# Halving the 512-element GpSimd operations in the state-space branch of a decoder trunk

## What was changed

Every GpSimd operation on 128 x 512 elements in the loop over layers is replaced by two on 128 x 256: the spread of B and C (8 operations a layer become 16), the last doubling step of each table (12 become 24), and the back rotations (24 become 48). The results are the same element by element. The new operations of a chain are ordered with the same semaphore as the old. TensorE's wait for the spread matrices counts two operations where it counted one.

```diff
--- before.py
+++ after.py
@@ -225,7 +225,7 @@
                  "act_e_out dve_e_out pe_combined split_hi split_lo unit_used")
 
         PER = dict(pe_f=1, act_qk=12, act_v=2, dve_fz=2, act_f=2, dve_f=9, act_u=2, act_cg=2, dve_cv=2,
-                   pool_mats=8, pe_mats=8, act_mats=8, pool_phase=2, pe_bu=4, dve_bu=4, dve_scan=4, pool_back=4,
+                   pool_mats=16, pe_mats=8, act_mats=8, pool_phase=2, pe_bu=4, dve_bu=4, dve_scan=4, pool_back=4,
                    pe_y=2, dve_z=2, act_gelu=1, pe_glu=2, act_glu=1, dve_glu=1, act_gate=24,
                    pe_s=8, dve_max=2, act_exp=16, dve_rs=2, act_p=16, pe_pt=8, act_pt=8, pe_att=4, act_att=8,
                    dve_conv=62, pe_ln=2, dve_ln=4, act_ln=1, act_conv=2, pe_out=12, dve_merge=4,
@@ -475,18 +475,20 @@
                         pool.wait_ge(S_["pe_mats"], l * PER["pe_mats"] + 4)
                     for c in range(2):
 
-                        o = mat_src[:, c].rearrange("p (j g h) -> p j g h", j=HJ, g=8)
-                        src = b_bar[:, c, half * HJ:(half + 1) * HJ]
-                        pool.tensor_tensor(
-                            o, src.rearrange("p j (o h) -> p j o h", o=1).to_broadcast([P, HJ, 8, GH]),
-                            b_mask[:].rearrange("p (j g o) -> p j g o", g=8, o=1).to_broadcast([P, HJ, 8, GH]),
-                            ALU.mult).then_inc(S_["pool_mats"], 1)
+                        for j in (slice(0, HJ // 2), slice(HJ // 2, HJ)):
+                            o = mat_src[:, c].rearrange("p (j g h) -> p j g h", j=HJ, g=8)[:, j]
+                            src = b_bar[:, c, half * HJ:(half + 1) * HJ][:, j]
+                            pool.tensor_tensor(
+                                o, src.rearrange("p j (o h) -> p j o h", o=1).to_broadcast([P, HJ // 2, 8, GH]),
+                                b_mask[:].rearrange("p (j g o) -> p j g o", g=8, o=1)[:, j].to_broadcast([P, HJ // 2, 8, GH]),
+                                ALU.mult).then_inc(S_["pool_mats"], 1)
                     for c in range(2):
-                        o = mat_src[:, 2 + c].rearrange("p (g s) -> p g s", g=8)
-                        pool.tensor_tensor(
-                            o, c_raw[:, c, l, half:half + 1].to_broadcast([P, 8, S]),
-                            c_mask[:, c].rearrange("p (g o) -> p g o", o=1).to_broadcast([P, 8, S]),
-                            ALU.mult).then_inc(S_["pool_mats"], 1)
+                        for g4 in (slice(0, 4), slice(4, 8)):
+                            o = mat_src[:, 2 + c].rearrange("p (g s) -> p g s", g=8)[:, g4]
+                            pool.tensor_tensor(
+                                o, c_raw[:, c, l, half:half + 1].to_broadcast([P, 4, S]),
+                                c_mask[:, c].rearrange("p (g o) -> p g o", o=1)[:, g4].to_broadcast([P, 4, S]),
+                                ALU.mult).then_inc(S_["pool_mats"], 1)
 
                 spread_matrices(0)
                 for half in range(2):
@@ -502,16 +504,21 @@
                     w, n = 1, 0
                     while w < T:
                         zj = j0 + half * HJ
-                        z_re, z_im = (rot_pow[:, c, n, zj:zj + HJ].rearrange("p (j o) -> p j o", o=1)
-                                      .to_broadcast([P, HJ, w]) for c in range(2))
-                        tmp = [back_tmp.rearrange("p c j t -> p (c j t)")[:, a * HJ * w:(a + 1) * HJ * w]
-                               .rearrange("p (j t) -> p j t", t=w) for a in range(2)]
-                        link(pool.tensor_tensor(tmp[0], cs[:, :, 0:w], z_re, ALU.mult))
-                        link(pool.tensor_tensor(tmp[1], sn[:, :, 0:w], z_im, ALU.mult))
-                        link(pool.tensor_tensor(cs[:, :, w:2 * w], tmp[0], tmp[1], ALU.subtract))
-                        link(pool.tensor_tensor(tmp[0], cs[:, :, 0:w], z_im, ALU.mult))
-                        link(pool.tensor_tensor(tmp[1], sn[:, :, 0:w], z_re, ALU.mult))
-                        last = pool.tensor_tensor(sn[:, :, w:2 * w], tmp[0], tmp[1], ALU.add)
+                        flat = back_tmp.rearrange("p c j t -> p (c j t)")
+                        for j, nj in ((0, HJ),) if w < P else ((0, HJ // 2), (HJ // 2, HJ // 2)):
+                            z_re, z_im = (rot_pow[:, c, n, zj + j:zj + j + nj].rearrange("p (j o) -> p j o", o=1)
+                                          .to_broadcast([P, nj, w]) for c in range(2))
+                            tmp = [flat[:, a * nj * w:(a + 1) * nj * w].rearrange("p (j t) -> p j t", t=w)
+                                   for a in range(2)]
+                            jj = slice(j, j + nj)
+                            link(pool.tensor_tensor(tmp[0], cs[:, jj, 0:w], z_re, ALU.mult))
+                            link(pool.tensor_tensor(tmp[1], sn[:, jj, 0:w], z_im, ALU.mult))
+                            link(pool.tensor_tensor(cs[:, jj, w:2 * w], tmp[0], tmp[1], ALU.subtract))
+                            link(pool.tensor_tensor(tmp[0], cs[:, jj, 0:w], z_im, ALU.mult))
+                            link(pool.tensor_tensor(tmp[1], sn[:, jj, 0:w], z_re, ALU.mult))
+                            last = pool.tensor_tensor(sn[:, jj, w:2 * w], tmp[0], tmp[1], ALU.add)
+                            if j + nj < HJ:
+                                link(last)
                         w, n = 2 * w, n + 1
                         if w < T:
                             link(last)
@@ -524,15 +531,19 @@
                     for q in range(2):
                         pair = 2 * half + q
                         pool.wait_ge(S_["dve_scan"], l * PER["dve_scan"] + pair + 1)
-                        y_re, y_im = (state[:, c, 2 * q:2 * q + 2] for c in range(2))
-                        c_, s_ = (phase[:, c, 2 * q:2 * q + 2] for c in range(2))
-                        ta, tb = back_tmp[:, 0], back_tmp[:, 1]
-                        link(pool.tensor_tensor(ta, y_im, s_, ALU.mult))
-                        link(pool.tensor_tensor(tb, y_re, s_, ALU.mult))
-                        link(pool.tensor_tensor(y_re, y_re, c_, ALU.mult))
-                        link(pool.tensor_tensor(y_im, y_im, c_, ALU.mult))
-                        link(pool.tensor_tensor(y_re, y_re, ta, ALU.subtract))
-                        pool.tensor_tensor(y_im, y_im, tb, ALU.add).then_inc(S_["pool_back"], 1)
+                        for a in range(2):
+                            y_re, y_im = (state[:, c, 2 * q + a] for c in range(2))
+                            c_, s_ = (phase[:, c, 2 * q + a] for c in range(2))
+                            ta, tb = back_tmp[:, 0, a], back_tmp[:, 1, a]
+                            link(pool.tensor_tensor(ta, y_im, s_, ALU.mult))
+                            link(pool.tensor_tensor(tb, y_re, s_, ALU.mult))
+                            link(pool.tensor_tensor(y_re, y_re, c_, ALU.mult))
+                            link(pool.tensor_tensor(y_im, y_im, c_, ALU.mult))
+                            link(pool.tensor_tensor(y_re, y_re, ta, ALU.subtract))
+                            last = pool.tensor_tensor(y_im, y_im, tb, ALU.add)
+                            if a == 0:
+                                link(last)
+                        last.then_inc(S_["pool_back"], 1)
                         pool.wait_ge(S_["pool_back"], l * PER["pool_back"] + pair + 1)
             pool.wait_ge(S_["dve_merge"], DEPTH * 4)
             pool.dma_start(gain_rows, t["g_ffn"][1].rearrange("(o d) -> o d", o=1).to_broadcast([P, D])).then_inc(g["ffn_gain_in"], 16)
@@ -1398,7 +1409,7 @@
                     pe.wait_ge(S_["act_att"], l * PER["act_att"] + 4)
                     pe.wait_ge(S_["act_pt"], l * PER["act_pt"] + 4)
                 for n in range(4):
-                    pe.wait_ge(S_["pool_mats"], l * PER["pool_mats"] + 4 * half + n + 1)
+                    pe.wait_ge(S_["pool_mats"], l * PER["pool_mats"] + 8 * half + 2 * n + 2)
                     for j in range(HJ):
                         ins = pe.transpose(bank[n][:, j * P:(j + 1) * P], mat_src[:, n, j * P:(j + 1) * P], ident[:])
                     ins.then_inc(S_["pe_mats"], 1)
```

## The computation

```python
D_MODEL, SEQ, DEPTH = 1024, 256, 2
SSM_GROUP, SSM_GROUPS, SSM_STATE = 16, 16, 64

def s5_ssm(u, a_re, a_im, log_dt, b_re, b_im, c_re, c_im, d_skip, w_glu):
    uf = u.astype(jnp.float32).reshape(B, L, SSM_GROUPS, SSM_GROUP)
    lam = lax.complex(a_re, a_im)
    dt = jnp.exp(log_dt)[:, None]
    a_bar = jnp.exp(lam * dt)
    b_bar = ((a_bar - 1.0) / lam)[..., None] * lax.complex(b_re, b_im)
    bu = jnp.einsum('blgh,gph->blgp', uf.astype(jnp.complex64), b_bar)
    _, xs = lax.associative_scan(combine, (a_seq, bu), axis=1)    # x[t] = a_bar x[t-1] + bu[t]
    y = jnp.real(jnp.einsum('blgp,ghp->blgh', xs, c)) + d_skip * uf
    y = jax.nn.gelu(y.reshape(B, L, SSM_W))
    val, gate = jnp.split(y @ w_glu, 2, axis=-1)
    return val * jax.nn.sigmoid(gate)
```

## Baseline

| | before |
|---|---|
| median of 3 runs | 1727.18 us (1724.81 to 1728.6) |
| the profiled execution's own time | 1728.31 us |
| its span in the trace | 1726.5 us |
| mean granted TensorE clock | 0.984 of full speed |
| TensorE matmuls busy | 1655.7 us, 96% |
| VectorE busy | 1356.6 us, 79% |
| ScalarE busy | 1058.9 us, 61% |
| GpSimd busy | 258.1 us, 15%, 315 instructions |
| GpSimd's share of the chain that ended last | 6% |

### Profiler output for the unedited kernel

The page is one execution under the profiler, slowest core; times in us unless marked ns, Lnnn a source line. Parts: engine busy times, 40 slices in busy tenths (PEclk is TensorE's granted clock), DMA queues, the critical chain, the costliest instruction groups (busy, mean ns, idle before and its releaser), DMA issues.

```text
span 1726.5 us, 24076 instructions
## 1 busy us (share of the span) xinstructions
PE 1655.7 (96%) x9104; PEld 1442.2 (84%) x9104; DVE 1356.6 (79%) x1157; ACT 1058.9 (61%) x988; POOL 258.1 (15%) x315
## 2 busy tenths in 40 slices
PE   6989899999999989799999999999999999999997
PEld 6979888999899988588888888888888888888885
DVE  6997466445589756788998987988988988978986
ACT  6545435433546442576776776776776767767775
POOL 2977500000365740000000000000000000000000
PEclk9989999999999999899999999999999999999998
DMA  7433344555444324799999999999999999999992
GB/s 204 156 98 99 106 165 158 189 179 194 155 149 137 98 91 142 268 370 339 363 357 349 359 362 345 350 370 340 349 367 342 356 364 344 356 352 358 352 373 108
DMA packets 236818, 453.77 MB, mean 263 GB/s; under 512 B 12890, under 2 KB 86906, under 8 KB 236746
## 3 DMA queue, kind: packets, MB, share of 16 engines
q1 hardware_dynamic: 235861, 451.51, 73.8%
q0 software_dynamic: 608, 1.21, 0.3%
q10 hardware_dynamic: 277, 0.08, 0.0%
HBM read 451.72 MB, written 1.05 MB: 262 GB/s over the span
## 4 chain that ended last, share of the span: by engine, by line
PE 73%; DVE 14%; POOL 6%; issue 4%; ACT 2%; DMA 1%; SPq 0%; DVEq 0%; ACTq 0%; POOLq 0%
PE bank L1355 22%; PE bank L1357 21%; PE bank L1356 21%; PE bank L1351 6%; DVE conv_acc L1054 3%; DVE raw_lo L889 2%; PE bank L1635 1%; DVE arena L1019 1%; DVE unit_lo L1186 1%; POOL arena L511 1%; ACT unit_hi L801 1%; POOL arena L512 1%; DMA arena<-in_w_in 1%; DVE arena L1008 1%; POOL arena L530 1%
## 5 line engine op out<-in xcount | busy, mean ns | idle before, releaser
L1186 DVE TENSOR_TENSOR unit_lo<-arena,unit_hi 128x2048 fp32r<-128x2048 f32 x336 | 764.2, 2289 | 126.7 <-ACT unit_hi L801 125.7
L801 ACT ACTIVATE unit_hi<-arena 128x2048 fp32r<-128x2048 f32 x336 | 643.9, 1919 | 214.0 <-PE bank L1357 214.0
L1355 PE MATMUL bank<-unit_hi,picked_hi 128*128 128x512 f32 x896 | 354.8, 396 | 1.7 <-DVE unit_lo L1186 1.6
L1357 PE MATMUL bank<-unit_hi,picked_lo 128*128 128x512 f32 x896 | 350.0, 391 | 0.0
L1356 PE MATMUL bank<-unit_lo,picked_hi 128*128 128x512 f32 x896 | 349.3, 390 | 0.0
L1355 PE MATMUL bank<-hT_hi,raw_hi 128*128 128x256 f32 x960 | 280.1, 292 | 18.3 <-DVE raw_lo L889 12.3
L1356 PE MATMUL bank<-hT_lo,raw_hi 128*128 128x256 f32 x960 | 275.4, 287 | 0.0
L1357 PE MATMUL bank<-hT_hi,raw_lo 128*128 128x256 f32 x960 | 275.3, 287 | 0.0
L889 DVE TENSOR_TENSOR raw_lo<-arena,raw_hi 128x2048 fp32r<-128x2048 f32 x83 | 198.1, 2391 | 98.1 <-ACT raw_hi L579 97.3
L1355 PEld LDWEIGHTS bank<-hT_hi,raw_hi 128*128 128x128 f32 x960 | 188.1, 196 | 22.4 <-issue 16.3
L1355 PEld LDWEIGHTS bank<-unit_hi,picked_hi 128*128 128x128 f32 x896 | 168.4, 188 | 38.1 <-DVE unit_lo L1186 4.6
(11 more groups left out here) (318 smaller groups left out, 1893.0 us busy)
## 6 DMA issues: line engine op xcount, KB each, us to landing
arena<-in_moe_w_gate SPq DMA_DIRECT2D x112, 1024.0 KB, 7.0
arena<-in_moe_w_up SPq DMA_DIRECT2D x112, 1024.0 KB, 7.1
arena<-in_moe_w_down SPq DMA_DIRECT2D x112, 1024.0 KB, 6.8
arena<-in_w_in SPq DMA_DIRECT2D x42, 1024.0 KB, 5.0
arena<-in_ffn_w_gate SPq DMA_DIRECT2D x11, 1024.0 KB, 5.2
arena<-in_ffn_w_up SPq DMA_DIRECT2D x11, 1024.0 KB, 5.2
arena<-in_ffn_w_down SPq DMA_DIRECT2D x11, 1024.0 KB, 4.9
arena<-in_w_o SPq DMA_DIRECT2D x8, 1024.0 KB, 4.8
```

Source lines behind the costliest of these rows:

```text
L801: act.activation(unit_hi[:, q], unit_raw[:, r], ACT.Copy).then_inc(g["split_hi"], 1)
L1186: dve.tensor_tensor(unit_lo[:, q], unit_raw[:, r], unit_hi[:, q].bitcast(F32), ALU.subtract).then_inc(g["split_lo"], 1)
L1355: pe.matmul(o, lhs_hi, rhs_hi, start=first, stop=False)
L1357: return pe.matmul(o, lhs_lo, rhs_hi, start=False, stop=last)
```

## Expected

The prediction took TensorE to set the pace overall, with a chain through GpSimd three times behind its one stop in each layer's token mixing. Terms: 1727 + 15 - 5 = 1737 us, shaded to 1736, range 1730 to 1742.

## On the chip

Change in run time: +0.57%.

| | before | after |
|---|---|---|
| median | 1726.44 us, 4 runs (1724.81 to 1728.6) | 1736.84 us, 4 runs (1735.09 to 1738.51) |
| span of the profiled execution | 1726.5 us | 1735.3 us |
| granted TensorE clock, mean | 0.984 | 0.983 |
| GpSimd busy, instructions | 258.1 us, 315 | 283.9 us, 403 |
| VectorE busy | 1356.6 us | 1343.4 us |

The ratio of after to before is 1.0057, 95% interval 1.0045 to 1.0069: 10.4 us slower by the medians. GpSimd's share of the chain is no measure of this cost: with only the second and the fourth back rotation of each layer halved it stayed at 6%, and the kernel took 7.0 us longer.

What follows compares the result with a forecast made beforehand.

Steps and rivals of the forecast that it cites:

- a sum of +15 and -5, minus 1: Whole kernel: about 15 us added, about 5 us given back, 1737 shaded to 1736 because TensorE's own work covers some delay.
- GpSimd is on the chain three times in each layer: Each layer's token mixing: three GpSimd groups lie on the chain of waits, so their added time reaches the end, +6.5 us a layer.
- TensorE stops once in each layer's token mixing: Token mixing: TensorE, which sets the pace, stops once for GpSimd's last back rotation, 4.1 us in the second layer.
- A halved operation costs 0.36 us more, a group of six 2.2 us: GpSimd: 1.29 us on 512 elements becomes 2 x 0.79 + 0.07 = 1.65 us; three groups a layer lie on the chain.
- In the first layer the first table is ready only 0.3 us before it is needed, +1.9 us: First layer: the first table is finished 0.3 us before the rotation needing it, so halving adds about 1.9 us there.
- The spread matrices are off the path: Spread of B and C on GpSimd: claimed to be off the path; no added time was given for it.
- The first and third back rotations have slack: Each layer's first and third back rotations on GpSimd: 4.30 and 3.60 us of slack before the next scan ends.
- Shorter GpSimd operations hold VectorE for less and return 5 us: Second layer's forget gates and both layers' rotations: each VectorE hold shortens by 0.3 to 0.5 us, returning about 5 us.
- The strongest way to the other side: VectorE's convolution and low-part operations: shorter holds there bring VectorE earlier to every rotation, repaying the added GpSimd time; about 1724 us.

## Afterwards

### Why the predicted time was right, and which of its terms were not

**Main cause.** The change made the kernel 10.4 us slower (1726.44 to 1736.84 us) because each GpSimd operation of a chain ordered by a semaphore costs about 0.26 us beside the time for its elements, and halving adds such operations where VectorE and TensorE wait for them. Three runs show it. With only the second and fourth back rotation of each layer halved, which the next table and TensorE wait for, the kernel took 7.0 us longer; with only the first and third halved, as many operations with slack behind them, 1.5 us less, with an interval that holds zero. With the second and fourth in quarters it took 18.8 us longer, and the timelines give 1.34, 0.80 and 0.53 us from start to start on 512, 256 and 128 elements, a fixed 0.26 us beside 2.1 ns an element.

The Trainium skill, "GPSIMD Engine Reference", section "Elementwise — side-by-side cycle accounting", has about 2.6 cycles per element for a two-input operation of GpSimd at 1.2 GHz; an estimate from that page is 2.17 ns an element, and the 2.1 ns of these traces agree. It does not hold for every form: the operations of the table that read one factor for all tokens of a tile took 1.12 us from start to start on 512 elements and 0.69 us on 256, which is 1.7 ns an element and again 0.26 us fixed. The same section lists a dispatch through two software hops and a join of eight cores as costs paid once for each instruction. The traces show no split of the 0.26 us into such parts, but part of it is the ordering: operations with no semaphore between them cost 0.14 us each where VectorE did not disturb them (the last part has the rows).

**The forecast, 1736 us in a range of 1730 to 1742,** was met to 1 us, but from a sum of +15 and -5, minus 1. The terms that the runs bear out are 9.4 us for six groups of six operations and 3.0 us for the first table of the first layer, together +12.4; what is left to the measured 10.4 is -2, and the rows below show about 1.4 us of it. Two errors of size cancelled, and that was luck.

- *GpSimd is on the chain three times in each layer (second pair's back rotation, second table, fourth pair's back rotation), so its added time reaches the end.* Right. The delay against the kernel before grew from 3.0 to 5.8 us and from 6.3 to 8.9 us between the first and the third rotation of VectorE in the two layers. The four halved back rotations account for 7.0 us.
- *TensorE stops once in each layer's token mixing, for the last back rotation.* That wait was there (4.1 us), but it was not the only one: over the whole execution TensorE also waited 12.3 us for low parts of weights. After the change it waited 3.9 us for these and 13.2 instead of 2.7 us for VectorE's rotations, so most of the new waiting came ahead of the stop that was named.
- *A halved operation costs 0.36 us more, a group of six 2.2 us.* The mechanism held and the term was too large: 0.26 us and 1.6 us. It was taken from an operation on 256 elements in the table, 0.79 us, beside which VectorE was busy; undisturbed, the same form takes 0.73 us. The six groups counted so cost 9.4 us and not 13.
- *In the first layer the first table is ready only 0.3 us before it is needed, +1.9 us.* It was too small: the first rotation of VectorE came 3.0 us later. Halving the tables alone moved it by 1.65 us, halving the spread of B and C alone by 1.37 us.
- *The spread matrices are off the path.* This step failed at VectorE's first rotation. GpSimd spreads the first half before it builds the first table, on the same in-order queue; the four operations took 4.44 us and the eight 5.94 us, and VectorE waits for the end of that table. With the spread alone halved the first rotation came 1.37 us later. Whether that reaches the end by itself stays open: the kernel took 1.6 us more (interval from -0.3 to +2.8 us), and in its trace only 0.4 us of the delay was left at the end of the layer's token mixing.
- *The first and third back rotations have slack.* Right, but just: with all parts of the change the third ran from 611.29 to 624.95 us in the second layer, the scans ended at 624.42 us, and the fourth began at 625.03 us. The 3.6 us of slack were used up, and 0.5 us more, because the third rotation grew by 3.25 us: 1.6 us for six added operations, the rest for waits behind VectorE.
- *Shorter GpSimd operations hold VectorE for less and return 5 us.* The holds did get shorter where they were looked for, but they moved, and most of the gain was lost again. In the second layer the run of forget-gate operations took 5.42 us instead of 8.37 us, a gain of 2.95 us; then the four groups of eight convolution taps, over which GpSimd's longer work now stretches, took 17.9 us instead of 16.2 us, and the low-part subtractions between them 0.9 us more. From the start of the forget gates to the first rotation only 0.3 us was gained (36.87 to 36.59 us). In the fourth pair's rotation two operations lost their holds (1.72 and 1.59 us became 0.69 us each, -1.93 us), and the four scans behind them went from 2.87 to 4.36 us (+1.49 us). In the second pair's it was -1.03 and +0.91 us. The first layer's two rotations show the same trades (-1.9 and +1.5 us, -1.0 and +0.9 us).

These are the rows of the kernel after for the first of these trades, VectorE's timeline (start and duration in us, form, count): the forget gates, and the first two groups of eight taps.

```profile
498.64 2.86 DVE L1046 TENSOR_SCALAR f_right<-f_sum,f_scale,f_shift 64x256 f32<-64x256 f32 x4
501.54 2.79 DVE L900 TENSOR_TENSOR raw_lo<-arena,raw_hi 128x2048 fp32r<-128x2048 f32 x1
504.25 5.65 DVE L1065 SCALAR_TENSOR_TENSOR conv_acc<-conv_in,cols,conv_acc 128x256 f32<-128x256 f32 x8
509.83 2.28 DVE L900 TENSOR_TENSOR raw_lo<-arena,raw_hi 128x2048 fp32r<-128x2048 f32 x1
512.03 5.42 DVE L1065 SCALAR_TENSOR_TENSOR conv_acc<-conv_in,cols,conv_acc 128x256 f32<-128x256 f32 x8
```

The same stretch in the kernel before:

```profile
492.92 4.95 DVE L1035 TENSOR_SCALAR f_right<-f_sum,f_scale,f_shift 64x256 f32<-64x256 f32 x4
497.91 2.29 DVE L889 TENSOR_TENSOR raw_lo<-arena,raw_hi 128x2048 fp32r<-128x2048 f32 x1
500.12 3.25 DVE L1054 SCALAR_TENSOR_TENSOR conv_acc<-conv_in,cols,conv_acc 128x256 f32<-128x256 f32 x8
503.29 2.28 DVE L889 TENSOR_TENSOR raw_lo<-arena,raw_hi 128x2048 fp32r<-128x2048 f32 x1
505.49 3.25 DVE L1054 SCALAR_TENSOR_TENSOR conv_acc<-conv_in,cols,conv_acc 128x256 f32<-128x256 f32 x8
```

The four forget-gate operations fell from 4.95 to 2.86 us; the sixteen taps rose from 6.50 to 11.07 us. Of the sixteen taps that follow, the first eight were held before (6.43 us) and less so after (3.60 us), because GpSimd's spread of the second half, which starts later now, meets other taps.

**The strongest way to the other side,** that shorter holds on the convolution and the low-part operations repay the added time (1724 us), did not come about. Total VectorE busy time fell by 13.2 us (1356.6 to 1343.4), so holds did get shorter in sum, but mostly where VectorE was ahead and then waited for GpSimd anyway: its wait for the second table of the second layer grew from 2.55 to 7.49 us. In the first layer the last four convolution taps before the first rotation fell from 5.28 to 3.20 us, and VectorE, which had come just as the first table was ready, now waited 7.91 us for it.

**Was it not contention after all?** A GpSimd operation that meets one of VectorE's wide low-part subtractions (128 x 2048 elements, about 2.3 us) takes about 1.9 us longer. From the start of the second pair's back rotation to the end of the second table in the second layer there are five such meetings before (550.65 to 594.70 us) and five after (556.62 to 603.61 us). The stretch grew from 44.05 to 46.99 us, 2.94 us for 12 added operations, 0.25 us each. The meetings explain none of it: they only moved, from one in the back rotation and four in the table to three and two.

### What to carry to other kernels

Before cutting or merging operations of an engine, read from the trace the start-to-start spacing at two sizes, on operations that no other engine holds up: the part that does not shrink is what each cut costs, here 0.26 us for GpSimd's operations with a semaphore between them and 0.14 us without, and it is paid only where something waits for that engine, so place decides and not the busy time. When a shorter operation is to free another engine, follow that engine to its next wait: a hold removed from one operation was mostly paid by the next two. Look also at what stands ahead of the waited-for work in the same in-order queue, as the spread matrices did.

### What the runs showed of the hardware

- GpSimd and VectorE hold each other up when both work on on-chip tiles, in either direction. In the last rotation of the second layer VectorE's two operations between two on-chip tiles took 1.72 and 1.59 us beside GpSimd operations on 512 elements. In the halved kernel they took 0.69 us each, and it was GpSimd's operations that waited: 1.14 and 1.29 us instead of 0.74. The rotation's operations with one operand in the matmul accumulators took 0.67 to 0.69 us in every case. The Trainium skill, "SBUF — State Buffer", section "Who interferes with whom", says that a VectorE instruction with two inputs in SBUF (the on-chip tiles) contends with a GpSimd instruction that reads SBUF, and that the ports they share are an exclusive lock. These rows agree.

```profile
618.52 0.74 POOL L538 TENSOR_TENSOR arena<-arena 128x256 f32<-128x256 f32 x1
619.33 1.29 POOL L539 TENSOR_TENSOR arena<-arena 128x256 f32<-128x256 f32 x1
```

  These are two neighbouring operations of GpSimd's timeline in the kernel after; the second began as VectorE's operation between two on-chip tiles did (619.33 us) and was held by it. Beside the scans that follow both engines were slowed, neither by the other's whole operation: a scan took 1.05 us instead of 0.69, a GpSimd operation 1.00 instead of 0.74.

- A cut costs about half as much without a semaphore between the parts. The spread operations are not ordered one behind the other. In the second layer VectorE did not disturb the first four, and the trace has them before and after as

```profile
458.61 2.08 POOL L480 TENSOR_TENSOR hn<-b_bar,b_mask 128x512 f32<-128x512 f32 x2 [257.20 <-PE bank L1378]
460.63 2.05 POOL L486 TENSOR_TENSOR hn<-c_raw,c_mask 128x512 f32<-128x512 f32 x2
```

```profile
465.41 2.36 POOL L481 TENSOR_TENSOR hn<-b_bar,b_mask 128x256 f32<-128x256 f32 x4 [256.92 <-PE bank L1389]
467.72 2.33 POOL L488 TENSOR_TENSOR hn<-c_raw,c_mask 128x256 f32<-128x256 f32 x4
```

  This is 4.07 us for four wholes and 4.64 us for eight halves, 0.14 us for each added operation, where ordered ones cost 0.26 us. Beside a busy VectorE in the first layer the same cut took 4.44 to 5.94 us, 0.37 us for each; that place alone would mislead. No run took the semaphores out of a chain, so that they are the difference is read from two kinds of operation and not tested.

- Whether the first and third back rotations in halves alone gain something (-1.5 us, ratio 0.9985 to 1.0003) was not settled.
